# The end of a hybrid decoder layer on eight cores: the norm chain moved ahead of the ple unit, and the last gate columns taken in two halves

## The chip, the cores and the metric

The kernel runs on all 8 NeuronCores of one Trainium2 chip. The metric is the device time in microseconds of the slowest core. The cores share nothing while they run: each one reads its own inputs from memory and writes its own piece of the output.

## The reference, cut to what matters

One decoder layer, 256 tokens, 2048 features, everything in float32. The part that the change touches is the end, from `out` on:

```python
h = rms_norm(x, pre_norm_g[i])
proj = jnp.einsum('bsd,dn->bsn', h, w_in[i])
...
merged = jax.nn.sigmoid(g_a) * y_a + jax.nn.sigmoid(g_b) * y_b
out = jnp.einsum('bsd,de->bse', merged, w_out[i])
x = x + rms_norm(out, post_norm_g[i])
e = jnp.einsum('bsp,pd->bsd', p[i].astype(x.dtype), w_ple[i])
gate = jax.nn.sigmoid(jnp.einsum('bsd,de->bse', x, w_ple_gate[i]))
x = x + gate * e
```

Ahead of it stand the projections (two attention branches with their queries, keys, values and gates) and the attention itself.

## The kernel before, in words

**Tiling.** Four groups of cores take 64 tokens each (OWN), and the two cores of a group take 1024 of the 2048 output features each. All projections of the own tokens are computed by both cores of a group. Keys and values are needed for all 256 tokens.

**The stream of units.** Every weight is read once, in 123 units of 1 MB (128 partitions by 2048 float32, `w_st`, a ring of 10). SP issues one DMA a unit (L372) as soon as the unit ten places back has been used (`unit_done`); the last unit, 122, comes as two DMAs of 512 KB (L376). The order of the units is written out by hand: LIGHT is a list of column blocks of 512, four units each, and HEAVY puts the key and value units (kb, vb, ka, va) at fixed places from 1 to 77. The end of the order is: units 98 to 113 the four blocks of `out` (113 the last of block 3), unit 114 `ple` (both column blocks of w_ple), units 115 to 118 gate block 0, units 119 to 122 gate block 1.

**A unit of a 512-column block** is four matmuls of 512 columns (`halves`, L821): the activations of the own 64 tokens are the stationary operand, the weights stream. Feature tiles of even number go to rows 0 to 63 of the accumulator, those of odd number to rows 64 to 127, and the two halves are added later. A float32 matmul leaves two records in the trace, so a unit is x8. Accumulators are four PSUM banks `acc`, taken round and round (BANK, `take_bank`).

**After a block.** AFTER says behind which unit which task of the block is put, on every engine in the same order, each engine doing its own share: ScalarE evacuates the accumulator into `chunk` (L468); TensorE "folds" it (L893), four matmuls against a folding matrix that add the two halves and turn the 64 rows into columns, into one of two banks `tp`; then ScalarE or VectorE reads `tp`. The two banks are used in turn, in the order of the list T_USES.

**The norm chain.** For each block of `out`: ScalarE squares the folded block into `out_sq` (L499), VectorE multiplies it by the gain into `out_g` (L756), TensorE sums the squares over partitions into `sc` (L899). After block 3: VectorE makes the mean square (L612), POOL raises it to the power -0.5 (L442), VectorE puts it on a diagonal (L616), TensorE spreads it over the partitions into `yv` (L905), VectorE forms x_new in four pieces of 4 feature tiles (L770, L772). A gate unit j waits for piece j of x_new (`xn_ready`). In the kernel before, AFTER puts the fold of out block 3 and all that follows, to new_sum, behind unit 114, together with the eviction and the two folds of the ple blocks (`e`). On TensorE the order is thus: unit 113, unit 114 (ple), fold of out 3, its sums, folds e 0 and e 1, spread, unit 115.

**The end.** Gate block 0 is evacuated behind unit 118, folded behind unit 119; ScalarE takes the tanh (L501), VectorE computes (tanh+1)*e and adds x_new (L779, L781), SP stores 128 KB (L379). Gate block 1 goes the same way behind unit 122.

Of the kernel before, what the change touches and what calls it, by code (L numbers as in the profile page):

```python
# [11 lines left out]
ALU = mybir.AluOpType  # L12
# [5 lines left out]
P = 128  # L18
# [42 lines left out]
HEAVY = {1: ("kb", 0, 0), 5: ("ka", 0, 0), 9: ("vb", 0, 0), 13: ("ka", 1, 0), 18: ("va", 0, 0), 19: ("va", 0, 1),  # L61
         25: ("ka", 2, 0), 30: ("ka", 3, 0), 37: ("va", 1, 0), 38: ("va", 1, 1), 44: ("ka", 4, 0), 50: ("ka", 5, 0),
         56: ("va", 2, 0), 57: ("va", 2, 1), 63: ("ka", 6, 0), 69: ("ka", 7, 0), 76: ("va", 3, 0), 77: ("va", 3, 1)}
LAST_OUT, LAST_GATE = ("out", D_MODEL // N - 1), ("gate", D_HALF // N - 1)


# [11 lines left out]
_bank = 0  # L78
for _c in sorted(LAST, key=LAST.get):
    BANK[_c] = _bank  # L80
    _bank += BANKS_OF.get(_c[0], 1)
U_END = len(UNITS)
GATES = D_HALF // N
PROJECTED = ("qb", "zb", "qa", "za", "ga", "gb")
# [13 lines left out]


for (_what, _n), _u in sorted(LAST.items(), key=lambda item: item[1]):  # L100
    if _what == "out":
        _last = _n == D_MODEL // N - 1
# [3 lines left out]
        _place(_u + (1 if _last else 2), "out_sums", (_what, _n))  # L106
        if _last:
            _place(_u + 1, "out_mean", 0)
    elif _what == "ple":
        _place(_u, "evacuate", ("ple", 0))  # L110
        for _i in range(GATES):
            _place(_u, "fold", ("e", _i))
        _place(_u, "out_scale", 0)
        for _i in range(D_MODEL // N):
            _place(_u, "new_sum", _i)
    elif (_what, _n) == LAST_GATE:
        for _task in ("evacuate", "fold", "result"):
            _place(_u, _task, (_what, _n))
    elif _what in FOLDED:
        _place(_u, "evacuate", (_what, _n))  # L120
# [37 lines left out]
for _u in range(U_END):  # L158
    for _task, _n in AFTER.get(_u, ()):
        if _task == "fold":  # L160
            T_USES.append(_n)
        elif _task in ("rest_sums", "rest_spread", "turn_v", "f_gates", "f_turn", "rotate_q", "rotate_k", "double_k", "probs_t"):
            T_USES.append((_task, _n))
T_INDEX = {use: i for i, use in enumerate(T_USES)}

# [18 lines left out]
def build(nc, w_stream, w_f, x_own, x_rest, p_own, small, out):  # L184
# [8 lines left out]
    with ctx:  # L193
# [89 lines left out]


        w_loaded = [sem(f"w_loaded{i}") for i in range(RING)]
        last_loaded = [sem(f"last_loaded{i}") for i in range(2)]
# [23 lines left out]
        pv_done, y_ready, m_ready = sem("pv_done"), sem("y_ready"), sem("m_ready")  # L310
        out_square, sums_done, out_ms, out_spread = sem("out_square"), sem("sums_done"), sem("out_ms"), sem("out_spread")
        xn_step, xn_ready = sem("xn_step"), sem("xn_ready")
        gate_tanh, gate_step, result_ready, stored = sem("gate_tanh"), sem("gate_step"), sem("result_ready"), sem("stored")

        def piece(i):
# [1 line left out]

        def unit_loaded(eng, u, half):

            if u in (0, U_END - 1):  # L320
                eng.wait_ge((last_loaded if u else first_loaded)[half], 16)
            else:
                eng.wait_ge(w_loaded[u % RING], 16 * (u // RING + (u % RING > 0)))

# [16 lines left out]

        def bank(what, n, i=0):
            return acc[(BANK[what, n] + i) % 4]

        def wide(ap, tiles):

# [8 lines left out]
        @block.sync  # L355
        def _(sp):
            sp.dma_start(own_sb[:, :], x_own).then_inc(x_loaded, 16)
            for i in range(2):
                k = slice(i * KT // 2, (i + 1) * KT // 2)
                sp.dma_start(xr[:, k, :], x_rest[:, k, :]).then_inc(rest_loaded[i], 16)  # L360
            sp.dma_start(small_sb[:, :], small).then_inc(small_loaded, 16)
            for i in range(2):
                c = slice(i * UNIT // 2, (i + 1) * UNIT // 2)
                sp.dma_start(w_st[:, 0, c], w_stream[0, :, c]).then_inc(first_loaded[i], 16)
            for u in range(1, U_END):
                if u == 2:
# [7 lines left out]
            for i in range(2):  # L374
                c = slice(i * UNIT // 2, (i + 1) * UNIT // 2)
                sp.dma_start(w_st[:, (U_END - 1) % RING, c], w_stream[U_END - 1, :, c]).then_inc(last_loaded[i], 16)  # L376
            for n in range(GATES):
                sp.wait_ge(result_ready, n + 1)
                sp.dma_start(out[:, n, :], gated[:, n, :]).then_inc(stored, 16)  # L379
            sp.wait_ge(stored, 16 * GATES)  # L380


        @block.gpsimd
# [62 lines left out]
        def _(act):  # L446
# [59 lines left out]
            def exp(p):  # L506
# [4 lines left out]
                    r_ = act.activation(row[:, 3, p:p + 1], sink_sb[:, p:p + 1], ACT.Exp, bias=row[:, 1, p:p + 1])  # L511
                r_.then_inc(exp_done, 1)

            def task(what, n):
                if what == "evacuate":
                    evacuate(*n)
                elif what == "fold":
                    folded(*n)
                elif what == "trig":
# [58 lines left out]
        def _(dve):  # L578
# [112 lines left out]
            def task(what, n):  # L691
# [76 lines left out]
                elif what == "new_sum":  # L768
                    k = slice(n * CT, (n + 1) * CT)
                    dve.tensor_tensor(x_new[:, k, :], out_g[:, k, :], wide(yv[:, 0:OWN], CT), ALU.mult).then_inc(xn_step, 1)  # L770
                    dve.wait_ge(xn_step, n + 1)
                    dve.tensor_tensor(x_new[:, k, :], x_new[:, k, :], x_sb[:, k, :], ALU.add).then_inc(xn_ready, 1)  # L772
                elif what == "result":
                    n = n[1]
                    k = slice(n * CT, (n + 1) * CT)
                    v = tiled(gated[:, n, :])
                    t_read(dve, ("e", n))
                    dve.wait_ge(gate_tanh, n + 1)
                    dve.scalar_tensor_tensor(out=v, in0=v, scalar=1.0, in1=eT[:, k, :], op0=ALU.add, op1=ALU.mult).then_inc(gate_step, 1)  # L779
# [37 lines left out]
        def _(pe):  # L817
# [22 lines left out]
            def unit(u):  # L840
                what, n, j = UNITS[u]
                units = UNITS_OF.get(what, 4)
                if j == 0:
                    take_bank(what, n, BANKS_OF.get(what, 1))
                if what in FOLDED:
                    if what in PROJECTED:
                        pe.wait_ge(own_ready, 1)
# [7 lines left out]
                    else:  # L855
                        pe.wait_ge(y_ready, (2 if what == "ya" else 0) + j + 1)
                        lhs, k0 = yT, SWA_PAIRS if what == "ya" else 0
                    for i in range(UK):
                        if i % 2 == 0:
                            unit_loaded(pe, u, i // 2)  # L860
# [95 lines left out]
            def task(what, n):  # L956
                if what == "fold":
# [3 lines left out]
                    pe.wait_ge(evacuated, evacuations(*src) + (n[1] if n[0] == "e" else 0))  # L961
                    pe.wait_ge(const_ready, 4 + 2 * SWA_KV)
                    turn_chunk(t_bank(n), chunk[:, f % FOLD_RING, :]).then_inc(t_done, 1)
                elif what == "rest_sums":
                    t_free(pe, (what, n))
                    pe.wait_ge(pair_sums, 8)
# [47 lines left out]
                elif what == "out_sums":  # L1014
                    pe.wait_ge(out_square, n[1] + 1)
                    sums(sc[0:OWN, 0:1], out_sq, range(n[1] * CT, (n[1] + 1) * CT)).then_inc(sums_done, 1)
                elif what == "out_scale":
                    pe.wait_ge(diagonal_ready, 2)
                    spread(yv[:, 0:OWN], diagonal[0:OWN, :]).then_inc(out_spread, 1)
                elif what == "scores":  # L1020
                    scores(n)
                elif what == "probs_t":
# [20 lines left out]
def stream(w_in, w_o_fox, w_o_swa, w_out, w_ple, w_ple_gate, features, own):  # L1043
# [5 lines left out]
    for what, n, j in UNITS:  # L1049
# [16 lines left out]
        elif what == "out":  # L1066
            units.append(cut(features(features(w_out)[rows].T).T[:, n * N:(n + 1) * N], UK))
        elif what == "gate":
            units.append(cut(features(w_ple_gate)[rows, own][:, n * N:(n + 1) * N], UK))
# [68 lines left out]
```

## Time and profile before

| | us |
|---|---|
| timed runs, median (lowest to highest) | 441.4 (413.76 to 447.92) |
| the profiled execution, its own time | 410.88 |
| its span on the slowest core, core 1 | 409.0 |
| spans of the eight cores | 401.1 to 409.0 |
| busy in the span: TensorE, ScalarE, VectorE, GpSimd | 367.3, 104.7, 101.7, 30.4 |
| DMA, mean over the span | 323 GB/s, 132.10 MB |

All rows of the trace are from that one execution, on core 1 unless they say otherwise. Times are from the start of the span. PE is TensorE's matmuls, PEld its weight loads, DVE VectorE, ACT ScalarE, POOL GpSimd, SP the queue that issues the DMAs. Matmul records end some 0.17 us later than the next one can start. PEclk is the share of the full TensorE clock (2.4 GHz) that was granted.

### The profile page before, as it was taken

To read this page: it belongs to the slowest core of one execution; us is meant where nothing else is said; L and a number is where in the kernel's file an instruction comes from. 1 tells how busy PE (TensorE), PEld (TensorE's weight loads), DVE (VectorE), ACT (ScalarE), POOL (GpSimd) and SP (SyncE) were. 2 spreads that over 40 slices of the span, in tenths; PEclk is the share of its full clock that TensorE was granted. 3 is DMA by queue.
4 is the path that set the end of the run, shared out by engine and by line. 5 is a ranking of instruction groups with operands and counts; after the bars stand their busy time and mean duration, and the time that the engine had idled before them with its cause. 6 is when DMAs were issued, how large, how long until landed. Compare 5 with 4: busy or idle time off the path is not lost.

```text
span 409.0 us, 5464 instructions; the slowest of 8 cores (401.1 to 409.0 us)
## 1 busy us (share of the span) xinstructions
PE 367.3 (90%) x2236; PEld 216.4 (53%) x2236; DVE 101.7 (25%) x238; ACT 104.7 (26%) x222; POOL 30.4 (7%) x36
## 2 busy tenths in 40 slices
PE   0295999999999999999999999999999977767895
PEld 0174865667467468474759466568434423323532
DVE  3558042360413250412050202050000200000301
ACT  4814045071413341313150313241111100000200
POOL 3895000000000000000000000000000000000000
PEclk9997899999999999999999999999999999999789
DMA  7999999999999998999999999999999999999990
GB/s 211 324 332 340 349 343 345 342 314 339 344 341 338 323 345 264 300 316 303 335 345 344 286 325 346 344 333 349 346 345 342 328 333 349 344 342 349 345 346 32
DMA packets 19175, 132.10 MB, mean 323 GB/s; under 512 B 2128, under 2 KB 2640, under 8 KB 3664
## 3 DMA queue, kind: packets, MB, share of 16 engines
q1 hardware_dynamic: 19152, 131.76, 95.2%
q8 instruction: 18, 0.29, 0.4%
q14 instruction: 5, 0.04, 0.0%
HBM read 131.49 MB, written 0.26 MB: 322 GB/s over the span
## 4 chain that ended last, share of the span: by engine, by line
PE 78%; DMA 15%; POOL 2%; DVE 2%; issue 1%; ACT 1%; DVEq 0%; POOLq 0%
PE acc L821 38%; DMA w_st<-w_stream 14%; PE acc L825 9%; PE acc L826 9%; PE acc L827 8%; PE tp L893 6%; POOL chunk L421 2%; DMA own_sb<-x_own 1%; PE sc L915 1%; PE sc L925 1%; PE yv L952 1%; PE tp L989 1%; PE tp L1026 1%; DVE window L589 1%; PE yv L942 1%
## 5 line engine op out<-in xcount | busy, mean ns | idle before, releaser
L821 PE MATMUL acc<-w_st,h_own 128*64 128x512 f32 x512 | 121.3, 607 | 0.0
L821 PEld LDWEIGHTS acc<-w_st,h_own 128*64 128x64 f32 x512 | 33.6, 138 | 56.5 <-issue 54.2
L825 PE MATMUL acc<-hT,w_hi 128*128 128x256 f32 x160 | 47.6, 297 | 4.3 <-DVE w_lo L583 4.3
L583 DVE TENSOR_TENSOR w_lo<-w_st,w_hi 128x512 fp32r<-128x512 f32 x72 | 45.8, 698 | 12.8 <-ACT w_hi L453 12.7
L826 PE MATMUL acc<-hT,w_hi 128*128 128x256 f32 x160 | 46.1, 288 | 0.0
L827 PE MATMUL acc<-hT,w_lo 128*128 128x256 f32 x160 | 45.9, 287 | 0.0
L821 PE MATMUL acc<-w_st,gates 128*64 128x512 f32 x128 | 31.0, 601 | 13.1 <-DMA w_st<-w_stream 12.1
L893 PEld LDWEIGHTS tp<-fold,chunk 128*128 128x128 f32 x256 | 30.9, 191 | 21.9 <-issue 21.9
L453 ACT ACTIVATE w_hi<-w_st 128x512 fp32r<-128x512 f32 x72 | 39.3, 619 | 12.1 <-DMA w_st<-w_stream 6.6
L825 PEld LDWEIGHTS acc<-hT,w_hi 128*128 128x128 f32 x160 | 31.6, 198 | 9.8 <-issue 9.8
L825 PE MATMUL acc<-w_hi,hT 128*128 128x256 f32 x128 | 36.6, 286 | 0.0
L826 PE MATMUL acc<-w_lo,hT 128*128 128x256 f32 x128 | 36.0, 281 | 0.0
L827 PE MATMUL acc<-w_hi,hT 128*128 128x256 f32 x128 | 36.0, 281 | 0.0
L893 PE MATMUL tp<-fold,chunk 128*128 128x64 f32 x256 | 34.7, 279 | 0.7 <-issue 0.7
L826 PEld LDWEIGHTS acc<-hT,w_hi 128*128 128x128 f32 x160 | 31.7, 198 | 0.2 <-issue 0.2
L827 PEld LDWEIGHTS acc<-hT,w_lo 128*128 128x128 f32 x160 | 31.6, 198 | 0.0
L821 PE MATMUL acc<-w_st,yT 128*64 128x512 f32 x128 | 29.6, 599 | 0.0
L468 ACT ACTIVATE chunk<-acc 128x512 f32<-128x512 f32 x16 | 9.4, 597 | 75.7 <-PE acc L821 75.7
L825 PEld LDWEIGHTS acc<-w_hi,hT 128*128 128x128 f32 x128 | 24.1, 189 | 2.8 <-issue 2.8
L821 PEld LDWEIGHTS acc<-w_st,gates 128*64 128x64 f32 x128 | 9.1, 136 | 29.5 <-issue 21.6
L826 PEld LDWEIGHTS acc<-w_lo,hT 128*128 128x128 f32 x128 | 24.1, 189 | 0.0
L827 PEld LDWEIGHTS acc<-w_hi,hT 128*128 128x128 f32 x128 | 24.1, 189 | 0.0
(143 smaller groups left out, 247.5 us busy)
## 6 DMA issues: line engine op xcount, KB each, us to landing
w_st<-w_stream SPq DMA_DIRECT2D x121, 1024.0 KB, 13.4
w_st<-w_stream SPq DMA_DIRECT2D x4, 512.0 KB, 19.2
xr<-x_rest SPq DMA_DIRECT2D x2, 768.0 KB, 9.0
own_sb<-x_own SPq DMA_DIRECT2D x1, 538.5 KB, 5.6
small_sb<-small SPq DMA_DIRECT2D x1, 256.0 KB, 10.3
out_y<-gated SPq DMA_DIRECT2D x2, 128.0 KB, 1.8
values_mem<-w_f SPq DMA_DIRECT2D x1, 64.0 KB, 13.0
p_sb<-p_own SPq DMA_DIRECT2D x1, 64.0 KB, 13.6
```

The costliest lines, as they stand in the source:

```text
L421: pool.tensor_tensor(square[:, 0:half, :], square[:, 0:half, :], square[:, half:2 * half, :], ALU.add).then_inc(pair_sums, 1)
L453: act.activation(w_hi[:, h % PARTS, piece(i)], w_st[:, u % RING, piece(i)], ACT.Copy).then_inc(hi_ready, 1)
L468: act.activation(chunk[:, f % FOLD_RING, :], bank(what, n, i)[:, :], ACT.Copy, scale=scale).then_inc(evacuated, 1)
L583: dve.tensor_tensor(w_lo[:, u % RING, piece(i)], w_st[:, u % RING, piece(i)], w_hi[:, h % PARTS, piece(i)].bitcast(F32), ALU.subtract).the ...
L589: dve.tensor_scalar(window[:, :], key_sb[:, :], col[:, 1:2], MASKED, ALU.is_le, ALU.mult).then_inc(mask_step, 1)
L821: return pe.matmul(out_[rows, :], lhs, w_st[:, u % RING, cols], start=first, stop=last)
L825: pe.matmul(out_, lhs[0], rhs[0], start=start, stop=False)
L826: pe.matmul(out_, lhs[0], rhs[1], start=False, stop=False)
L827: return pe.matmul(out_, lhs[1], rhs[0], start=False, stop=stop)
L893: r_ = pe.matmul(out_[:, i * OWN:(i + 1) * OWN], src[:, i * P:(i + 1) * P], fold[:, :], start=True, stop=True)
L915: r_ = pe.matmul(sc[a * OWN:(a + 1) * OWN, 0:SEQ], qbT[rows, p, :], kbT[rows, p // (SWA_PAIRS // SWA_KV), :], start=True, stop=True)
L925: pe.matmul(sc[:, 0:SEQ], log_f_rows[:, t, :, :].rearrange("p a s -> p (a s)"), neg_tri[:, t, :], start=(t == 0), stop=False)
```

## The change

It has four parts. (1) The tasks of out block 3, fold to new_sum, are put behind unit 113, ahead of unit 114. (2) The spread moves out of the task list into the ple unit: TensorE does the two matmuls of the first ple block, waits for the diagonal, spreads, and does the two of the second. (3) The folds of e 0 and e 1 move behind unit 116. (4) Gate block 1 goes into two banks of 256 columns each. In units 119 to 121 each feature tile is multiplied with both column halves in turn; unit 122's weights are laid out anew, first all of column half 0, then all of half 1, and come in three DMAs (512, 256 and 256 KB). Each half has its own eviction (256 columns), fold (two matmuls), tanh, two VectorE operations and store (64 KB).

```diff
+LAST_PARTS, LN = 2, N // 2
+LT = LN // P
+LAST_PIECES = (0, UNIT // 2, 3 * UNIT // 4, UNIT)
...
+    if (_what, _n) == LAST_OUT:
+        for _task in ("evacuate", "fold", "out_gain", "out_sums"):
+            _place(_u, _task, (_what, _n))
+        _place(_u, "out_mean", 0)
+        _place(_u, "out_scale", 0)
+        for _i in range(D_MODEL // N):
+            _place(_u, "new_sum", _i)
...
     elif _what == "ple":
         _place(_u, "evacuate", ("ple", 0))
         for _i in range(GATES):
-            _place(_u, "fold", ("e", _i))
-        _place(_u, "out_scale", 0)
-        for _i in range(D_MODEL // N):
-            _place(_u, "new_sum", _i)
+            _place(_u + 2, "fold", ("e", _i))
     elif (_what, _n) == LAST_GATE:
-        for _task in ("evacuate", "fold", "result"):
-            _place(_u, _task, (_what, _n))
+        for _i in range(LAST_PARTS):
+            _place(_u, "last", _i)
```

SP, ScalarE and VectorE:

```diff
+            for i, (c0, c1) in enumerate(zip(LAST_PIECES, LAST_PIECES[1:])):
+                sp.dma_start(w_st[:, (U_END - 1) % RING, c0:c1], w_stream[U_END - 1, :, c0:c1]).then_inc(last_loaded[i], 16)
...
+            for i in range(LAST_PARTS):
+                c = slice(i * LT * OWN, (i + 1) * LT * OWN)
+                sp.wait_ge(part_ready, i + 1)
+                sp.dma_start(out[:, GATES - 1, c], gated[:, GATES - 1, c]).then_inc(stored, 16)
...
+            def last_evacuate(i):
+                if i == 0:
+                    f = len(FOLDS)
+                    act.wait_ge(t_done, T_INDEX[FOLDS[f - FOLD_RING]] + 1)
+                act.wait_ge(part_done, i + 1)
+                act.activation(last_chunk[:, i * LN:(i + 1) * LN], bank(*LAST_GATE, i)[:, 0:LN], ACT.Copy).then_inc(part_out, 1)
+
+            def last_gate(i):
+                act.wait_ge(t_done, T_INDEX["last", i] + 1)
+                c = slice(i * LT * OWN, (i + 1) * LT * OWN)
+                act.activation(gated[:, GATES - 1, c], t_bank(("last", i))[:, 0:LT * OWN], ACT.Tanh, scale=0.5).then_inc(part_tanh, 1)
...
+                elif what == "last":
+                    last_evacuate(n)
+                    if n:
+                        for i in range(LAST_PARTS):
+                            last_gate(i)
...
+                elif what == "last":
+                    k = slice((GATES - 1) * CT + n * LT, (GATES - 1) * CT + (n + 1) * LT)
+                    v = tiled(gated[:, GATES - 1, n * LT * OWN:(n + 1) * LT * OWN])
+                    if n == 0:
+                        t_read(dve, ("e", GATES - 1))
+                    dve.wait_ge(part_tanh, n + 1)
+                    dve.scalar_tensor_tensor(out=v, in0=v, scalar=1.0, in1=eT[:, k, :], op0=ALU.add, op1=ALU.mult).then_inc(part_step, 1)
+                    dve.wait_ge(part_step, n + 1)
+                    dve.tensor_tensor(v, v, x_new[:, k, :], ALU.add).then_inc(part_ready, 1)
```

TensorE:

```diff
+                    if u == U_END - 1:
+                        pe.wait_ge(last_loaded[0], 16)
+                        for q in range(LAST_PARTS):
+                            for i in range(UK):
+                                if q and i % 2 == 0:
+                                    pe.wait_ge(last_loaded[1 + i // 2], 16)
+                                k = UK * j + i
+                                at_ = (q * UK + i) * LN
+                                r_ = halves(bank(what, n, q)[:, 0:LN], lhs[:, k, :], u, slice(at_, at_ + LN), i, False,
+                                            k >= UK * units - 2)
+                            r_.then_inc(part_done, 1)
+                        return
+                    if (what, n) == LAST_GATE:
+                        unit_loaded(pe, u, 0)
+                        for i in range(UK):
+                            k = UK * j + i
+                            for q in range(LAST_PARTS):
+                                r_ = halves(bank(what, n, q)[:, 0:LN], lhs[:, k, :], u, slice(i * N + q * LN, i * N + (q + 1) * LN), i,
+                                            k < 2, False)
+                        r_.then_inc(unit_done, 1)
+                        return
...
                             r_ = halves(bank(what, n, c), p_sb[:, k, :], u, slice(k * D_HALF + c * N, k * D_HALF + (c + 1) * N), k,
                                         True, True)
+                        if c == 0:
+                            pe.wait_ge(diagonal_ready, 2)
+                            spread(yv[:, 0:OWN], diagonal[0:OWN, :]).then_inc(out_spread, 1)
...
+                elif what == "last":
+                    if n:
+                        pe.wait_ge(gate_tanh, GATES - 1)
+                    else:
+                        t_free(pe, (what, n))
+                    pe.wait_ge(part_out, n + 1)
+                    for i in range(LT):
+                        at_ = n * LN + i * P
+                        r_ = pe.matmul(t_bank((what, n))[:, i * OWN:(i + 1) * OWN], last_chunk[:, at_:at_ + P], fold[:, :],
+                                       start=True, stop=True)
+                    r_.then_inc(t_done, 1)
```

## Rows read from the trace of the kernel before

**Rows 1.** The page: granted clock and DMA share of the span's 40 slices, in tenths
```profile
PEclk9997899999999999999999999999999999999789
DMA  7999999999999998999999999999999999999990
```

**Rows 2.** Spans of the cores and mean granted TensorE clock: the slowest
```profile
core 1: 409.0 us, clock 0.982
```

**Rows 3.** Chain that ended last, core 1: start us, us, engine, what, line
```profile
378.29 1.94 PE acc L821 x8
380.23 1.05 PE tp L893 x8
...
381.74 0.63 PE sc L899 x8
382.36 1.93 PE tp L893 x16
384.29 0.44 PE yv L905 x2
...
385.75 11.53 PE acc L821 x40
397.27 1.03 PE tp L893 x8
398.31 5.30 PE acc L821 x24
...
404.35 1.09 PE tp L893 x8
...
406.41 0.42 DVE gated L781
```

**Rows 4.** Issues of units 115-121; 118, 119, 121 and 122 alone; us to landing
```profile
L372 SPq DMA_DIRECT2D w_st<-w_stream x7: 327/328/328, 352.4 to 371.1; - x7
...
DMA to landing us min/median/max: 27.6/28.5/28.8
...
L372 SPq DMA_DIRECT2D w_st<-w_stream x1: 328/328/328, 362.0 to 362.0; - x1
...
DMA to landing us min/median/max: 28.3/28.3/28.3
...
L372 SPq DMA_DIRECT2D w_st<-w_stream x1: 327/327/327, 365.3 to 365.3; - x1
...
DMA to landing us min/median/max: 28.5/28.5/28.5
...
L372 SPq DMA_DIRECT2D w_st<-w_stream x1: 328/328/328, 371.1 to 371.1; - x1
...
DMA to landing us min/median/max: 27.6/27.6/27.6
...
L376 SPq DMA_DIRECT2D w_st<-w_stream x2: 328/1032/1735, 374.3 to 374.6; - x2
...
DMA to landing us min/median/max: 25.7/26.1/26.5
```

**Rows 5.** Stretches of core 1: us, busy by engine, PEclk, DMA share, GB/s
```profile
380.30:384.40 4.10, 3.63 (x34) 3.41 (x34) 0.82 (x3) 1.82 (x5) 0.54 (x1) 1.00 1.01 354
384.40:391.30 6.90, 5.88 (x16) 2.04 (x18) 3.12 (x8) 0.31 (x1) 0.00 (x0) 0.51 0.99 335
```

**Rows 6.** Timeline of core 1: start us, us, engine, line, operation [idle before]
```profile
377.37 0.60 ACT L468 ACTIVATE chunk<-acc 128x512 f32<-128x512 f32 x1 [7.79 <-PE acc L821]
...
378.29 1.94 PE L821 MATMUL acc<-w_st,p_sb 128*64 128x512 f32 x8 [0.95 <-DMA w_st<-w_stream]
...
382.63 0.54 POOL L442 TENSOR_TENSOR r_col<-r_col,exponent 64x1 f32<-64x1 f32 x1 [173.59 <-DVE r_col L612]
383.20 0.25 DVE L616 TENSOR_SCALAR diagonal<-ident,r_col 64x64 f32<-64x64 f32 x1 [0.65 <-POOL r_col L442]
...
384.77 0.42 DVE L770 TENSOR_TENSOR x_new<-out_g,yv 128x256 f32<-128x256 f32 x1 [1.32 <-PE yv L905]
```

**Rows 7.** Timeline of TensorE, core 1, round 174 us
```profile
174.24 0.45 PE L942 MATMUL yv<-probsT,vb 128*64 128x64 f32 x8
```

**Rows 8.** ScalarE by form: line, shapes, count, busy us, mean ns, idle before
```profile
L468 ACT ACTIVATE chunk<-acc 128x512 f32<-128x512 f32 x16 | 9.4, 597 | 75.7 <-PE acc L821 75.7
...
L501 ACT ACTIVATE gated<-tp 128x256 f32<-128x256 f32 x2 | 0.8, 383 | 3.4 <-PE tp L893 3.4
```

**Rows 9.** VectorE by form: the same columns
```profile
L709 DVE TENSOR_TENSOR kbT<-tp,eT 128x512 f32<-128x512 f32 x1 | 0.7, 692 | 1.2 <-PE tp L1012 1.2
```

**Rows 10.** The page: issues of the stores, KB each, us to landing
```profile
out_y<-gated SPq DMA_DIRECT2D x2, 128.0 KB, 1.8
```

More of the change, by code:

```diff
@@ L80 @@
     BANK[_c] = _bank
-    _bank += BANKS_OF.get(_c[0], 1)
+    _bank += LAST_PARTS if _c == LAST_GATE else BANKS_OF.get(_c[0], 1)
 U_END = len(UNITS)
@@ L100 @@
 for (_what, _n), _u in sorted(LAST.items(), key=lambda item: item[1]):
-    if _what == "out":
-        _last = _n == D_MODEL // N - 1
+    if (_what, _n) == LAST_OUT:
[5 more added lines that the diff above has]
+            _place(_u, "new_sum", _i)
+    elif _what == "out":
         _place(_u, "evacuate", (_what, _n))
@@ L105 @@
         _place(_u + 1, "out_gain", (_what, _n))
-        _place(_u + (1 if _last else 2), "out_sums", (_what, _n))
-        if _last:
-            _place(_u + 1, "out_mean", 0)
+        _place(_u + 2, "out_sums", (_what, _n))
     elif _what == "ple":
@@ L161 @@
             T_USES.append(_n)
-        elif _task in ("rest_sums", "rest_spread", "turn_v", "f_gates", "f_turn", "rotate_q", "rotate_k", "double_k", "probs_t"):
+        elif _task in ("last", "rest_sums", "rest_spread", "turn_v", "f_gates", "f_turn", "rotate_q", "rotate_k", "double_k", "probs_t"):
             T_USES.append((_task, _n))
@@ L285, in build @@
         w_loaded = [sem(f"w_loaded{i}") for i in range(RING)]
-        last_loaded = [sem(f"last_loaded{i}") for i in range(2)]
+        last_loaded = [sem(f"last_loaded{i}") for i in range(len(LAST_PIECES) - 1)]
         hi_ready, lo_ready, unit_done = sem("hi_ready"), sem("lo_ready"), sem("unit_done")
@@ L312, in build @@
         xn_step, xn_ready = sem("xn_step"), sem("xn_ready")
+        part_done, part_out = sem("part_done"), sem("part_out")
+        part_tanh, part_step, part_ready = sem("part_tanh"), sem("part_step"), sem("part_ready")
         gate_tanh, gate_step, result_ready, stored = sem("gate_tanh"), sem("gate_step"), sem("result_ready"), sem("stored")
@@ L318, in unit_loaded @@
         def unit_loaded(eng, u, half):
-            if u in (0, U_END - 1):
-                eng.wait_ge((last_loaded if u else first_loaded)[half], 16)
+            if u == 0:
+                eng.wait_ge(first_loaded[half], 16)
             else:
@@ L343, in bank @@
             return acc[(BANK[what, n] + i) % 4]
+        last_chunk = chunk[:, len(FOLDS) % FOLD_RING, :]
         def wide(ap, tiles):
@@ L372, in _ @@
                     sp.dma_start(w_st[:, u % RING, :], w_stream[u]).then_inc(w_loaded[u % RING], 16)
[L374 to L377, printed above, removed]
+            for i, (c0, c1) in enumerate(zip(LAST_PIECES, LAST_PIECES[1:])):
+                sp.dma_start(w_st[:, (U_END - 1) % RING, c0:c1], w_stream[U_END - 1, :, c0:c1]).then_inc(last_loaded[i], 16)
+            for n in range(GATES - 1):
                 sp.wait_ge(result_ready, n + 1)
                 sp.dma_start(out[:, n, :], gated[:, n, :]).then_inc(stored, 16)
-            sp.wait_ge(stored, 16 * GATES)
+            for i in range(LAST_PARTS):
+                c = slice(i * LT * OWN, (i + 1) * LT * OWN)
+                sp.wait_ge(part_ready, i + 1)
+                sp.dma_start(out[:, GATES - 1, c], gated[:, GATES - 1, c]).then_inc(stored, 16)
+            sp.wait_ge(stored, 16 * (GATES - 1 + LAST_PARTS))
         @block.gpsimd
@@ L843, in unit @@
                 if j == 0:
-                    take_bank(what, n, BANKS_OF.get(what, 1))
+                    take_bank(what, n, LAST_PARTS if (what, n) == LAST_GATE else BANKS_OF.get(what, 1))
                 if what in FOLDED:
@@ L1016, in task @@
                     sums(sc[0:OWN, 0:1], out_sq, range(n[1] * CT, (n[1] + 1) * CT)).then_inc(sums_done, 1)
-                elif what == "out_scale":
-                    pe.wait_ge(diagonal_ready, 2)
-                    spread(yv[:, 0:OWN], diagonal[0:OWN, :]).then_inc(out_spread, 1)
                 elif what == "scores":
@@ L1068, in stream @@
         elif what == "gate":
-            units.append(cut(features(w_ple_gate)[rows, own][:, n * N:(n + 1) * N], UK))
+            block = features(w_ple_gate)[rows, own][:, n * N:(n + 1) * N]
+            if len(units) == U_END - 1:
+                units.append(np.concatenate([cut(block[:, q * LN:(q + 1) * LN], UK) for q in range(LAST_PARTS)], axis=1))
+            else:
+                units.append(cut(block, UK))
         else:
```

## The prediction

> **What bounds the kernel now.** I read the page first. DMA is at nine tenths or more in all slices of the span but the first and the last [rows 1]: the weights stream in without a break, and for most of the span nothing but bytes sets the time. The change moves no byte of that stream: every weight DMA is issued by 374.6 us, the last behind the release of unit 112, and the first instruction that the change touches runs at 377 us. So only the last 32 us can differ. The slowest core is core 1 [rows 2], and its trace is used throughout.
>
> Next, the chain that ended last, from 378.29 us [rows 3]. The reader is to see that it holds no DMA after the ple unit (114): TensorE is on it through 64+16 matmul records, two folds and the norm chain, to 403.61 (the last record's end; fold starts at 404.35). Then I asked when the last units land, issue plus time to landing: unit 115 at 352.4+28.8 = 381.2, 118 at 362.0+28.3 = 390.3, 119 at 365.3+28.5 = 393.8, 121 at 371.1+27.6 = 398.7, the two halves of unit 122 at 400.0 and 374.6+26.5 = 401.1 [rows 4]. TensorE ends 2.5 us behind the last byte. The end is bound by TensorE's lateness, which has two sources: the norm chain (gate units start at 385.75 although unit 115 had landed at 381.2), and the clock: 1.00 until 384.4, then 0.51, that is 1.2 instead of 2.4 GHz, until 391.3 [rows 5]. A unit of eight 512-column records takes 1.72 us at the high level (5.30 us for 24 records, less 0.17 of latency), twice that at the low one. Behind the last matmul stand eviction, fold, tanh, two adds and a store: 409.0-403.6 = 5.4 us.
>
> **The norm chain, moved ahead of the ple unit.** Unit 113's eviction ends at 377.37+0.60 = 377.97 [rows 6]. Before, its fold waited behind the ple unit until 380.23, and the ple unit for its landing until 378.29 (0.95 idle). Now the fold starts 0.08 behind the eviction, at 378.05. From fold start (380.23 in the chain, by the records 380.16) to the start of the sums was 1.58 us, so sums at 379.63, ending at 380.26 (0.63). Before, mean, power and diagonal then needed until 383.20+0.25 = 383.45, that is 1.09 us behind the sums' end at 382.36 [rows 3, 6]; now until 381.35. In that gap TensorE runs the first half of the ple unit, 4 records, 0.86 us, to 381.1, landed long before. The spread starts 0.1 behind the diagonal, at 381.45, and lasts 0.51: 381.96. From there to the first gate matmul was 385.75-384.73 = 1.02 us, two VectorE operations of 0.42 and hand-overs; the second half of the ple unit (0.86) fits below it. The gate starts at 382.98 instead of 385.75: **2.77 us sooner**. Of the 2.1 us that the sums gain, 0.95 is the old DMA wait of the ple unit filled; the 1.93 us of the two e folds no longer stand between the sums and the spread. That work isn't gone: it returns behind the second gate unit. VectorE now queues at the mean and the spread without older work behind it, and the power on POOL follows 173.59 us of idleness; both are free.
>
> **The gate units, one by one, at the high clock** (0.14 from landing to the first matmul, as unit 114 has it, or right behind the unit before; 116, 117 and 120 land between their neighbours, 2.5 to 3.4 apart). 115: 382.98 to 384.70. 116 (near 384.2): to 386.42. e folds: 1.93 to 388.4. 117: to 390.1. 118 (landed 390.3): 390.44 to 392.2. From here TensorE waits for bytes. 119 landed 393.8: starts 393.9.
>
> **Last columns in halves, units 119 to 121.** Each 512-column matmul becomes two of 256 with the same weights, now twice in succession on the same 64 output rows. Today the records run in pairs, one for rows 0 to 63 and one for 64 to 127, a pair every 0.43 us (5.30/12). With two matmuls in succession on one half, it matters whether the other half's start beside them. The nearest row is yv at L942: four records on one half, then four on the other, x8 in 0.45 us; the sums at L899, eight records on one half, take 0.63 [rows 3, 7]. Less the 0.22 of a last record that is four steps of 0.058 against seven: the halves ran beside each other though four records apart in program order. So I take 1.8 us a unit (1.72 if all is hidden; 3.42 if the records all follow one another, 16 at 0.214). 119 to 395.7, fold of gate 0 (1.03) to 396.7, 120 (lands between 393.8 and 398.7, near 396.2) to 398.5, 121 (landed 398.7) 398.85 to 400.6. Unit 122 lies column half by column half, alternating as before: 0.86 to 401.5, 0.86 to 402.3, its last two records past the landing of 401.1. Last record's end, with 0.17 latency, 402.47 against 403.61: **1.14 us**.
>
> The Trainium skill ("TensorE: Matmul & The Clock Gate", section "Measured speedup vs the span model") says that matmuls start and end strictly in program order. By that rule four records of a same-half couple and its neighbour would fill three steps instead of two; the 0.45 us of the yv row would have been 0.57. The trace speaks against it, but the row has 64 columns and not 256, so it stays a rival (A).
>
> **The tail.** Eviction 128x512 to 128x256: 0.597 to 0.383. Fold 8 to 4 records: the 8 in 1.09 us are spaced 0.11, so 0.45 less. Tanh 128x256 (0.383) to 128x128 and two VectorE operations (0.42, 128x512 0.692) to 128x128: by the slopes 0.11 and twice 0.13 less [rows 3, 8, 9]. Together **1.04 us**; between 0.66, if the narrow tanh and adds cost the same, and 1.28, if they halve. The first half's fold (0.45) runs while the second is evicted (0.38+0.1), its tanh and adds while the second is folded; uncovered they would cost up to 0.45. The stores become 64 KB each; 128 KB landed in 1.8 us [rows 10], and I book no gain (0 to 0.2). The third piece of the weight DMA: SP spends 0.33 to 1.7 us on an issue, 25 us ahead of the landing: nothing.
>
> **Sum.** 1.14+1.04 = 2.2 us. The profiled execution took 410.88 us for its span of 409.0: it becomes 408.7. That is 0.5%. The timed runs before were 413.76, 441.4 and 447.92, and no row tells why two stand 30 us above the profiled one; nothing in the change touches that. On the median shown, the forecast is 441.4-2.2 = **439.2 us**.
>
> **Rivals.**
> A. *The couples on one half stay in order*: three steps of 0.214 for four records, 2.57 us for units 119 to 121. 119 to 396.5, fold 397.5, 120 to 400.1, 121 to 402.6, 122 to 404.5 with latency: TensorE loses 0.9, the tail gives 1.04: -0.1 us. For: nothing on this engine at 256 columns shows otherwise. Against: yv.
> B. *The clock still falls.* Before, it fell at 384.4, 4.2 us behind the last 512-column record, with only folds, sums and spread between, and it fell on all eight cores at this place (mean 0.79 to 0.89 from 376 to 392 us on each; core 1 in [rows 5]). Now such work runs without a break only from 377.4 to 380.3, then come four 512-column records, and four more at 381.6. If it falls at the gate's start: 3.3 us lost over 6.6 us, unit 116 to 389.8, folds 391.8, 117 to 393.5, 118 to 395.3, 119 to 397.1, fold, 120 to 399.9, 121 to 401.7, 122 to 403.6: -1.0 us.
> C. *Slower than before*: the records of units 119 to 121 don't run beside each other at all. 3.42 us a unit: 119 to 397.3, fold 398.3, 120 to 401.7, 121 to 405.2, 122 to 407.1: 3.5 lost, 1.04 gained, **+2.4 us**. It decides from 2.6 us a unit upward, since 3 units, fold and unit 122 behind 393.9 then pass 404.65. Against it: yv, and the pairs of every unit today. With B it would be +3.8.
> D. *TensorE is ahead everywhere*, and the last landing alone counts: 401.1+0.14, one pair step of 0.43 for two 256-column matmuls, latency: 401.9. -1.7-1.04 = -2.8 us.
> That the change doesn't do what it says is no case: the fold of the last output block can't be held, its bank and chunk are free.
>
> **How the numbers follow.** Forecast 0.58 (408.7 on the profiled scale, own range 408.1 to 409.4); A 0.14, B 0.16, C 0.05, D 0.07: 410.8, 409.9, 413.3, 408.1. All lie within 2%, 8.2 us, which is about what a measurement of this kernel can tell from no change. The range for a median of runs must hold what the runs before already span, 410.9 to 447.9, less 2.8 below or plus 1 above: 407 to 449. The width is that of the runs shown, not of the change, for which -3 to +3.8 holds all. That a comparison comes out beyond 2% can come only from this scatter: 0.11 faster, 0.05 slower, 0.84 within.
>
> **What would show it right or wrong.** Right: the out_sq of the last block ahead of the ple matmuls, near 379.2 us; spread near 381.5; first gate matmul near 383; clock 1.00 throughout 380 to 392; DMA as releaser of TensorE at units 118, 119 and 121; units 119 to 121 at 1.7 to 1.9 us with records still in pairs; 4.3 to 4.4 us from the last matmul to the end. A shows as 2.6 us a unit, C as 3.4, B as a clock of 0.5 behind 383 us. A gate start later than 384 or a tail above 4.8 us would break the sum itself.

## The result, and the profile after

The changed kernel took 410.53 us (median of 16 runs) against 413.33 for the kernel before (16 runs as well), and the ratio of the two is **0.9946, 95% interval 0.992 to 0.9972**. The change makes the kernel faster by half a per cent, 2.2 us (1.2 to 3.3). Of the 16 times of the kernel before, 13 lie between 410.71 and 414.87 and three between 437 and 448, which the ratio leaves out as disturbed; the median of 441.4 that the prediction was put on came from three runs, two of which were such ones.

The profiled execution of the changed kernel took 410.81 us, its span is 409.0 us. That is the span of before to the tenth, so the spans alone show no gain: another core is the slowest now, and its stream of weights ended later. The page (granted clock and DMA share in 40 slices) and the list of cores:

```profile
PEclk9998999999999999999998999998999999999699
DMA  7999999999999998989999999999999999999993
```

```profile
core 1: 402.0 us, clock 0.984
...
core 6: 409.0 us, clock 0.970
```

In place of [rows 1, 2]: DMA is full up to the last slice, as before, and the clock still has its dip in the slice that holds the norm chain. Core 1, slowest of before at 409.0, now ends at 402.0; core 6 ends at 409.0. What has to be compared is therefore not the span but, core by core, two stretches: from the last weight landing to the end of the last matmul record (called lateness below), and from there to the end of the span (the tail). On core 6 the landings of unit 122's three pieces, and the chain that ended last, start us and us:

```profile
L383 SPq DMA_DIRECT2D w_st<-w_stream x3: 328/1974/3012, 374.3 to 376.7; - x3
...
DMA to landing us min/median/max: 26.9/28.0/28.3
```

```profile
371.72 29.36 DMA w_st<-w_stream
...
401.21 3.69 PE acc L858 x32
404.91 0.60 PE tp L1033 x4
...
405.53 0.28 ACT gated L535
...
405.91 0.30 DVE gated L807
...
406.77 0.29 DVE gated L809
```

In place of [rows 3, 4]: unit 121, issued at 371.72, lands at 401.08, and the chain goes back to it, a DMA; before there was none in the whole end. The last piece lands at 376.7+26.9 = 403.6, the last matmul record ends at 404.91. Lateness 1.3 us, against 2.4 on core 1 of before. Tail 409.0-404.9 = 4.1 us, against 5.4. The last addition starts at 406.77 and takes 0.29, so it ends 2.15 us behind the last matmul record, where before it was 406.41+0.42-403.61 = 3.2 [rows 3]; from there to the end of the span it is 2.0 us against 2.2. The timeline of the same core, in place of [rows 6]:

```profile
378.23 1.08 PE L954 MATMUL tp<-fold,chunk 128*128 128x64 f32 x8 [0.73 <-issue]
379.34 0.38 ACT L510 ACTIVATE out_sq<-tp 128x256 f32<-128x256 f32 x1 [1.21 <-PE tp L954]
...
381.54 0.68 PE L966 MATMUL yv<-diagonal,ones 64*128 64x64 f32 x2
...
383.91 5.60 PE L858 MATMUL acc<-w_st,x_new 128*64 128x512 f32 x16
...
389.44 2.00 PE L954 MATMUL tp<-fold,chunk 128*128 128x64 f32 x16
...
397.89 2.00 PE L858 MATMUL acc<-w_st,x_new 128*64 128x256 f32 x16
...
401.21 3.69 PE L858 MATMUL acc<-w_st,x_new 128*64 128x256 f32 x32 [1.33 <-DMA w_st<-w_stream]
404.14 0.39 ACT L530 ACTIVATE chunk<-acc 128x256 f32<-128x256 f32 x1 [5.76 <-PE acc L858]
...
404.94 0.38 ACT L530 ACTIVATE chunk<-acc 128x256 f32<-128x256 f32 x1 [0.42 <-PE acc L858]
```

The fold of the last out block starts at 378.23, 0.1 behind the eviction; the spread at 381.54; gate units at 383.91; the e folds at 389.44, behind unit 116. The narrow matmuls of unit 119 are 16 records in 2.00 us, and the 32 of units 121 and 122 take 3.69: less 0.17 for the last record that is 1.76 us a unit. TensorE waits 1.33 us for unit 121. Clock, in place of [rows 5], on core 6, and over one stretch on two other cores (us, busy by engine, PEclk, DMA share, GB/s):

```profile
377.50:381.10 3.60, 2.40 (x20) 1.63 (x20) 0.57 (x2) 0.98 (x2) 0.43 (x1) 1.00 1.01 341
381.10:387.90 6.80, 6.67 (x18) 2.19 (x18) 3.36 (x9) 1.08 (x2) 0.10 (x1) 0.50 1.00 336
```

```profile
core 0: us, PE busy (x) PEld busy (x) DVE busy (x) ACT busy (x) POOL busy (x), PEclk, DMA share, GB/s
376.00:392.00 16.00, 12.93 (x74) 6.18 (x74) 3.94 (x11) 2.84 (x6) 0.54 (x1) 1.00 0.99 341
...
core 4: us, PE busy (x) PEld busy (x) DVE busy (x) ACT busy (x) POOL busy (x), PEclk, DMA share, GB/s
376.00:392.00 16.00, 14.79 (x78) 6.74 (x76) 3.94 (x11) 2.83 (x6) 0.54 (x1) 0.89 1.00 343
```

On core 6 it fell from 1.00 to 0.50, the 1.2 GHz level, at 381.1, and stayed there for 6.8 us. It fell on cores 4, 5 and 7 too, for 3.4, 6.8 and 3.4 us, and not on 0 to 3 (core 0 has 1.00 over the whole stretch). On all four it fell while records of the first half of the ple unit were running, so the second half took 1.6 to 1.8 us instead of 0.9, and the gate started 6.4 to 6.6 us behind the last out matmul (6.42 on core 6); on cores 0 to 3 it was 5.50. Before it was 8.0 to 8.7 on all eight. The stores of the last two halves (KB each, us to landing), in place of [rows 10]:

```profile
out_y<-gated SPq DMA_DIRECT2D x2, 64.0 KB, 1.5
```

### The profile page after: what moved, and what is told of

It reads as the page before. It is cut to its first block, busy times and chain, and to the rows that moved or that the text cites. A ratio compares the mean times of both kernels' runs of the same rounds, so it can differ in the third digit from the quotient of the medians.

```text
span 409.0 us, 5535 instructions; the slowest of 8 cores (402.0 to 409.0 us)
## 1 busy us (share of the span) xinstructions
PE 372.7 (91%) x2268; PEld 221.8 (54%) x2268; DVE 100.4 (25%) x240; ACT 105.2 (26%) x224; POOL 30.2 (7%) x36
## 4 chain that ended last, share of the span: by engine, by line
PE 77%; DMA 18%; DVE 2%; SPq 1%; ACT 0%; issue 0%; DVEq 0%
PE acc L858 37%; DMA w_st<-w_stream 18%; PE acc L862 9%; PE acc L863 9%; PE acc L864 9%; PE tp L954 6%; PE sc L976 1%; PE sc L986 1%; PE yv L1013 1%; PE tp L1061 1%; PE tp L1095 1%; PE yv L1003 1%; PE sc L989 1%; DVE causal L616 0%; DVE w_f_pair L745 0%; DVE w_lo L611 0%
## 5 line engine op out<-in xcount | busy, mean ns | idle before, releaser
L858 PE MATMUL acc<-w_st,h_own 128*64 128x512 f32 x512 | 123.2, 615 | 0.0
L862 PE MATMUL acc<-w_hi,hT 128*128 128x256 f32 x128 | 37.8, 295 | 0.0
L864 PE MATMUL acc<-w_hi,hT 128*128 128x256 f32 x128 | 37.1, 290 | 0.0
L863 PE MATMUL acc<-w_lo,hT 128*128 128x256 f32 x128 | 37.1, 290 | 0.0
L862 PEld LDWEIGHTS acc<-w_hi,hT 128*128 128x128 f32 x128 | 25.7, 201 | 2.8 <-issue 2.8
L863 PEld LDWEIGHTS acc<-w_lo,hT 128*128 128x128 f32 x128 | 25.7, 201 | 0.0
L864 PEld LDWEIGHTS acc<-w_hi,hT 128*128 128x128 f32 x128 | 25.7, 201 | 0.0
```

What stands on the lines that cost most here:

```text
L858: return pe.matmul(out_[rows, :], lhs, w_st[:, u % RING, cols], start=first, stop=last)
L862: pe.matmul(out_, lhs[0], rhs[0], start=start, stop=False)
L863: pe.matmul(out_, lhs[0], rhs[1], start=False, stop=False)
L864: return pe.matmul(out_, lhs[1], rhs[0], start=False, stop=stop)
```

## The experiments

Theory: the weight stream sets the end; what the change gives is the tail, 1.1 to 1.3 us, and what TensorE's lateness can still give back, 0.3 us on average. Rival: the 1.9 to 2.9 us by which the gate starts sooner come through to the end. All ratios are to the kernel before, run on the same chip beside each; e1, e2, e3 and e5 ran on one chip, e4, e4b, e6 and e7 on another. Lateness, tail and gate start are read from each core's chain and DMA rows of one execution, as shown for core 6; low, mean and high of eight cores. The last column is another reading of the time: the mean span of the eight cores over all runs that the ratio counts, less that of the kernel before beside it, with two standard errors; for the changed kernel the spans of before were not kept.

| kernel | ratio (95%) | gate start behind last out matmul | lateness: low, mean, high | tail | clock fell in the chain | mean span, change |
|---|---|---|---|---|---|---|
| before | 1 | 8.0 to 8.7 | 1.12, 1.52, 2.42 | 5.4 | 8 cores | 0 |
| changed | 0.9946 (0.992 to 0.9972) | 5.5 to 6.6 | 0.81, 1.19, 1.35 | 4.1 | 4 | - |
| e1 chain alone | 0.9996 (0.9972 to 1.002) | 5.5 to 6.4 | 1.12, 1.20, 1.32 | 5.4 | 1 | -0.2 ± 0.6 |
| e2 halves alone | 0.9945 (0.9925 to 0.9966) | 8.1 to 9.3 | 0.79, 1.42, 2.14 | 4.1 | 8 | -1.8 ± 0.5 |
| e3 unit 121 split | 0.9941 (0.9919 to 0.9964) | 5.5 to 6.6 | 0.70, 0.76, 0.81 | 4.1 | 3 | -1.5 ± 1.1 |
| e5 gaps filled | 0.9949 (0.9929 to 0.997) | 5.5 | 0.82, 1.22, 1.36 | 4.1 | 0 | -1.3 ± 0.6 |
| e4 chain 1 us longer | 0.9966 (0.9948 to 0.9983) | 6.3 to 7.2 | 0.74, 1.12, 1.66 | 4.1 | 5 | -1.1 ± 0.5 |
| e4b chain 3 us longer | 1.0002 (0.9987 to 1.0018) | 7.8 to 8.7 | 0.83, 1.76, 3.23 | 4.1 | 8 | -0.1 ± 0.5 |
| e6 split and fill | 0.9954 (0.9935 to 0.9973) | 5.5 | 0.71, 0.78, 0.83 | 4.1 | 0 | -1.6 ± 0.4 |
| e7 split, chain late | 0.9976 (0.9951 to 1.0002) | 8.3 to 9.8 | 0.75, 1.21, 2.18 | 4.1 | 8 | -1.1 ± 0.5 |

In nine of the ten profiled executions the slowest core is the one whose last weights landed last, as the theory asks; in the tenth, e4b, it is the one with the highest lateness.

**e1, the moved chain alone.** The kernel before with the new places of the out, ple and e tasks and the spread in the ple unit:

```diff
 before.py -> e1
+    if (_what, _n) == LAST_OUT:
+        for _task in ("evacuate", "fold", "out_gain", "out_sums"):
+            _place(_u, _task, (_what, _n))
...
-            _place(_u, "fold", ("e", _i))
+            _place(_u + 2, "fold", ("e", _i))
...
+                        if c == 0:
+                            pe.wait_ge(diagonal_ready, 2)
+                            spread(yv[:, 0:OWN], diagonal[0:OWN, :]).then_inc(out_spread, 1)
```

> The kernel before with the moved norm chain, the spread inside the ple unit and the later e folds alone; gate block 1 stays whole. My theory: the weight stream sets the end, and TensorE's lateness behind the last landing is what the moved chain can give back. Gate units should start 5.5 to 6.5 us behind the end of the last out matmul instead of 8.0 to 8.7, and the last matmul record should end 1.1 to 1.4 us behind the last weight landing on every core (before: 1.1 on the best core, 2.4 on core 1, mean 1.5), with the tail unchanged at 5.4 us. Time 0.3 us less on average, 1 us at most: ratio 0.997 to 1.000. Rival: the 2.2 to 3 us of the chain come through to the end, ratio 0.993 to 0.995, and the last matmul ends less than 0.5 us behind the last landing.

The ratio is 0.9996: no gain that can be measured, though the gate starts 5.5 us behind the last out matmul on seven of eight cores. The chain of its slowest core, 7, and its last two weight DMAs:

```profile
399.82 3.65 PE acc L822 x16
...
404.20 1.09 PE tp L897 x8
...
406.26 0.42 DVE gated L782
```

```profile
L377 SPq DMA_DIRECT2D w_st<-w_stream x2: 327/1252/2177, 374.3 to 374.7; - x2
...
DMA to landing us min/median/max: 26.7/27.1/27.5
```

TensorE started on unit 121 when it had landed, ran 16 records in 3.65 us and ended at 403.47, 1.3 us behind the landing at 374.7+27.5 = 402.2. The sooner gate start has turned into waiting for bytes. The rival asked for a ratio of 0.993 to 0.995 and a lateness below 0.5; the interval starts at 0.9972 and the lowest lateness is 1.12, so it falls.

**e2, the halves alone.** The changed kernel with the tasks and the spread back at their old places:

```diff
 after.py -> e2
-    if (_what, _n) == LAST_OUT:
-        for _task in ("evacuate", "fold", "out_gain", "out_sums"):
-            _place(_u, _task, (_what, _n))
...
+            _place(_u, "fold", ("e", _i))
-            _place(_u + 2, "fold", ("e", _i))
...
-                        if c == 0:
-                            pe.wait_ge(diagonal_ready, 2)
-                            spread(yv[:, 0:OWN], diagonal[0:OWN, :]).then_inc(out_spread, 1)
```

> The kernel before with gate block 1 in two column halves alone (its DMA pieces, evictions, folds and stores with it); the norm chain stays behind the ple unit. My theory: the tail from the last matmul's end to the end of the span is 4.1 us instead of 5.4, the gate start stays 8.0 to 8.7 us behind the last out matmul, and the lateness behind the last landing stays at 1.1 to 2.5 us, so 1.0 to 1.3 us less: ratio 0.9970 to 0.9975, the larger share of the whole change. Rival: the narrow matmuls of units 119 to 121 eat it, because TensorE has no slack there while the chain is late: 16 records in more than 2.2 us, lateness above 3 us on the late cores, ratio 1.000 or more.

The ratio is 0.9945, as that of the whole change. It lies outside the 0.9970 to 0.9975 expected, and the upper end of its interval, 0.9966, just misses them, so the traces (tail 1.25 us shorter, lateness 0.1) account for 1.35 of a measured 2.3 (1.4 to 3.1) us. What the rest is, or whether it is scatter, stays open. The mean span is 1.8 us shorter, with two standard errors of 0.5, which does hold the 1.35. That a ratio can be off by so much shows in e7 below, which has the same late chain and the same halves, with unit 121 split besides, and came to 0.9976. Chain and last DMAs of its slowest core, 1:

```profile
377.57 1.94 PE acc L857 x8
...
384.95 11.73 PE acc L857 x48
...
397.71 5.38 PE acc L857 x48
403.10 0.60 PE tp L1029 x4
...
404.96 0.29 DVE gated L808
```

```profile
L382 SPq DMA_DIRECT2D w_st<-w_stream x3: 328/1580/3034, 373.8 to 375.8; - x3
...
DMA to landing us min/median/max: 25.3/26.0/26.2
```

Here TensorE never waits from 384.95 on: 48 narrow records, of units 120 to 122, in 5.38 us, where before 24 wide ones took 5.30 [rows 3]. So the halves cost TensorE 0.1 us over three units, even where nothing hides them. It ends 2.0 us behind the landing at 375.8+25.3 = 401.1, and the kernel gains all the same, by its tail.

**e3, unit 121 in two DMAs.**

```diff
 after.py -> e3
+                if u == U_END - 2:
+                    for i in range(2):
+                        c = slice(i * UNIT // 2, (i + 1) * UNIT // 2)
+                        sp.dma_start(w_st[:, u % RING, c], w_stream[u, :, c]).then_inc(next_loaded[i], 16)
...
+                            if u == U_END - 2 and i % 2 == 0:
+                                pe.wait_ge(next_loaded[i // 2], 16)
```

> The changed kernel with unit 121 also coming in two DMAs of 512 KB, TensorE starting on each as it lands. My theory: in the changed kernel TensorE starts on unit 121 only when all of it is there, some 2.5 us before the last byte, and then has 3.7 us of matmuls, so it ends 1.3 us behind the last landing; with the split it ends 0.7 to 0.9 us behind it, 0.5 us less than the changed kernel, ratio 0.9930 to 0.9940 to the kernel before. Rival: the lateness comes from the narrow matmuls' own throughput or from the wait for the last pieces, and stays at 1.3 us: ratio 0.9946 as the change.

Lateness is 0.70 to 0.81 us on all eight cores instead of 0.81 to 1.35: on this point the trace decides for the theory. What set the end of TensorE on most cores of the changed kernel was the size of the last but one unit, a single DMA. (Cores 5 and 7 had 0.81 and 0.83 without the split: there unit 121 landed 3.4 and 3.2 us ahead of the last byte, on the others 2.5.) The slowest core, 7:

```profile
373.13 27.89 DMA w_st<-w_stream
...
401.16 1.95 PE acc L863 x16
403.11 0.60 PE tp L1041 x4
```

```profile
L388 SPq DMA_DIRECT2D w_st<-w_stream x3: 2106/2616/3007, 373.1 to 377.9; - x3
...
DMA to landing us min/median/max: 24.4/25.9/27.9
```

The last landing is 377.9+24.4 = 402.3, the last matmul record ends at 403.11. The chain goes back to the first half of unit 122, landed at 401.0. The 0.4 us on average are too little to show in the time: 0.9941 against 0.9946, with intervals of 0.002 to each side. The ratio lies a hair outside the 0.9930 to 0.9940 expected.

**e5, the gaps filled.** Two matmuls of 256 columns into the bank of gate 0, which is overwritten later, ahead of the last out fold and of its sums:

```diff
 after.py -> e5
+            def keep_busy():
+                pe.wait_ge(evacuated, evacuations("out", 2))
+                for i in range(2):
+                    pe.matmul(bank("gate", 0)[i * OWN:(i + 1) * OWN, 0:N // 2], h_own[:, i, :], h_own[:, 0:N // 2 // OWN, :],
+                              start=True, stop=True)
...
+                    if n == LAST_OUT:
+                        keep_busy()
```

> The changed kernel with four extra matmuls of 256 columns, two while TensorE waits for the eviction of the last out block and two while it waits for its squares; their output is overwritten. My theory: the granted clock stays at 1.00 from 376 to 392 us on every core (in the changed kernel it fell on five of eight cores), the gate starts 5.5 us behind the last out matmul on all of them, and the time doesn't change against the changed kernel, since TensorE waits for unit 121 on the fallen cores too: ratio 0.994 to 0.996 to the kernel before. Rival: the fallen clock costs the slowest core what the price of the low level says, 1 us and more: ratio 0.991 to 0.992. A third: the clock falls all the same, and the extra matmuls do nothing.

The clock stays up on all eight cores; core 6 stands for them:

```profile
core 6: us, PE busy (x) PEld busy (x) DVE busy (x) ACT busy (x) POOL busy (x), PEclk, DMA share, GB/s
376.00:392.00 16.00, 13.88 (x80) 6.46 (x80) 3.94 (x11) 2.83 (x6) 0.54 (x1) 1.00 0.99 336
```

The gate starts 5.5 us behind the last out matmul everywhere, the lateness is 1.22 on average as it was 1.19, and the ratio is 0.9949 against 0.9946. The fallen clock costs the changed kernel nothing that can be measured at its end; of its four cores with a fallen clock two, 5 and 7, had the lowest lateness. (The expectation counts a fifth core as fallen; on core 1 it fell and rose again ahead of the chain.)

**e4 and e4b, a longer chain.** Three and nine memsets of 128x256 on GpSimd ahead of the power:

```diff
 after.py -> e4 (e4b: 9 of them, on three buffers in turn)
             pool.wait_ge(out_ms, 1)
+            for i in range(3):
+                pool.memset(idle[:, i, :], 0.0).then_inc(idle_step, 1)
```

> The changed kernel with three memsets of 128x256 on GpSimd ahead of the power of the norm chain, some 0.9 us more in the chain. My theory: TensorE waits 0.8 to 3.6 us for bytes in the gate units of the changed kernel, so a gate start 0.9 us later (6.4 to 7.5 us behind the last out matmul) is taken up by those waits, and the lateness behind the last landing stays at 0.8 to 1.4 us: the time is that of the changed kernel, ratio 0.993 to 0.997. Rival: the chain's length reaches the end one for one, lateness 2.1 us, ratio 0.997 or more.

> The same with nine memsets, some 3 us more. My theory: here the slack is used up, since the clock falls on every core in so long a stretch without wide matmuls and the two e folds now come behind the gate start: gate start 8.5 to 9.5 us behind the last out matmul, lateness 2 to 3.7 us on most cores, so 1 to 2.4 us more than the changed kernel: ratio 0.997 to 1.001. Rival: the byte stream covers this too, lateness 1.3 us, ratio 0.9945.

Parts of the chains of the slowest cores, 5 of e4 and 4 of e4b:

```profile
381.54 0.50 POOL idle L456 x2
...
383.56 6.64 PE acc L862 x20
...
403.95 0.60 PE tp L1037 x4
```

```profile
379.79 1.83 POOL idle L458 x7
...
383.65 6.62 PE acc L864 x20
390.27 1.93 PE tp L960 x16
...
398.59 5.38 PE acc L864 x48
```

With some 0.8 us more the mean lateness is 1.12, no worse than the 1.19 of the changed kernel; one core, at 1.66, is outside what was expected. On core 5 the slack is just used up: gate at 383.56, from there no wait for bytes, and the end 1.33 behind the landing. The ratio of 0.9966 doesn't separate theory and rival; the lateness does, for the theory. With 2.4 us more the gain is gone, 1.0002. On core 4 the gate units run 20 records in 6.62 us at the low level from 383.65 on, the e folds come behind them, and TensorE ends 3.2 us behind the last landing. Three cores are above 2 us and not most, so the mean, 1.76, came out lower than expected. This is where the length of the chain begins to decide. But the traces don't account for the whole loss: lateness 0.24 above the kernel before and a tail 1.25 shorter would still leave 1.0 us of gain, and the mean span shows 0.1. Some 0.3 us of the time lie outside the spans of the cores: time less slowest span is 2.1 to 2.2 us in all ten runs of e4b, and 1.7 to 1.9 in the other kernels. The rest, some 0.6 us by these numbers, stays open.

**e6, split and fill together.** The edits of e3 and e5 in one kernel.

> The changed kernel with unit 121 in two DMAs and the four extra matmuls together. My theory: the clock stays high, TensorE waits for bytes on all cores and ends 0.7 to 0.85 us behind the last landing on every one of them, tail 4.1: the same as the split alone within the measurement, ratio 0.992 to 0.995. Rival: without the fallen clock another 0.3 us or more comes off, ratio below 0.992.

Lateness 0.71 to 0.83 us on every core at a clock that never fell, and ratio 0.9954 (0.9935 to 0.9973), where the rival asked for less than 0.992. Nothing more comes off, the rival falls.

**e7, split, with the chain late.** e2 with the split of e3.

> The column halves and unit 121 in two DMAs, but with the norm chain behind the ple unit as in the kernel before. My theory: here the moved chain is missed, since TensorE is late on most cores: lateness 0.8 to 2.2 us, mean 1.3 to 1.5, against 0.76 with the moved chain, so 0.6 us more on average than the changed kernel with the split: ratio 0.9945 to 0.996. Rival: the chain's place makes no difference even then: lateness 0.7 to 0.8 on all cores, ratio 0.994.

The chain of its slowest core, 5:

```profile
384.84 11.72 PE acc L862 x48
...
397.59 5.38 PE acc L862 x48
402.97 0.60 PE tp L1037 x4
```

TensorE runs without a wait from 384.84 to 402.97, behind its last landing at 401.07 by 1.9 us. Lateness is 1.21 on average against 0.76 in e3 and 0.78 in e6, two cores at 1.9 and above: less than the 1.3 expected, but a gap of 0.4 us. The ratio, 0.9976, missed the 0.9945 to 0.996 expected. Against e3 the times point the same way as the lateness, though the intervals overlap by 0.0013; against e6, on the same chip, the mean span is 0.5 us longer, which is the gap in lateness, with two standard errors of 0.5. Against e2, which differs by the split alone, the ratio is higher and not lower, so these times can't carry the conclusion by themselves. What the lateness says is that the moved chain is worth some 0.4 us once the last units come in smaller pieces; while they don't, it is worth the 0.3 us of e1, too little to be measured.

## Why the prediction was right or wrong

- **The step that failed is the last of the sum: "On the median shown, the forecast is 441.4-2.2 = 439.2 us".** The sum had been made against an execution of 410.88 us and gave 408.7. I then moved it to a median of three runs, of which two were of another kind, and the text itself said that no row explained them. The number on record is 29 us from the 410.53 measured and 6% above the 413.33 of before, and the range of 407 to 449 holds the time only because it was stretched over both. What the argument had was a ratio, 408.7/410.88 = 0.9947; the measured one is 0.9946.
- **That this ratio agrees is in part luck.** It was made of 1.14 us of TensorE's end and 1.04 of tail. e1 shows the first to be nothing that can be measured (0.9996, at most 1.1 us by its interval; 0.3 us by the mean lateness, 1.52 to 1.20). The fault is one of selection: the working took core 1, the slowest of one execution, whose lateness of 2.42 us was the highest of eight, where the mean was 1.52 and the best 1.12. On such a core the step came out as worked: lateness 1.28 forecast (402.47-401.19), 1.29 to 1.35 measured on six cores. But in the next execution another core is the slowest, mostly for the sake of its stream. e2 is the other side: the halves alone came to the same ratio, 0.9945. What the traces account for is 1.25 us of tail and 0.33 of lateness, 1.6 of the 2.2 us measured; the rest is within the interval of 1.2 to 3.3.
- **Norm chain.** 2.77 us sooner was forecast; with the clock up it was 5.50 against 8.36, 2.9 us, and 1.9 on the four cores where the clock fell. Order and hand-overs came as worked out.
- **Narrow matmuls.** 1.8 us a unit forecast, 1.76 measured. The 16 records of unit 119 in 2.00 us, against 1.94 for eight wide ones [rows 3], leaves no room for rival A's 2.57 us or C's 3.42. The Trainium skill ("TensorE: Matmul & The Clock Gate", section "The mechanism") has matmuls start and end strictly in program order. This trace does not agree: by that order the unit would take the 2.57 us of rival A, so records for the other 64 output rows must have started beside those ahead of them in the program, four records apart, as the yv row had it. The records don't name their output rows; this is read from the spacing.
- **Rival B, the clock,** was given 0.16 and came true on four of eight cores. Its price at the end was not the 1.2 us that it had over the forecast, but nothing that can be measured (e5): a slower TensorE only shortened its waits for bytes.
- **Tail.** 1.04 us forecast, 1.25 measured. Eviction, fold, tanh and adds are as sized: 3.2 to 2.15 us, 1.07 together. The term at fault is the store, booked at nothing: from the last addition to the end of the span it was 0.2 us less, and 64 KB landed in 1.5 us where 128 KB took 1.8 [rows 10].
- **Rival D**, TensorE in time everywhere, had 0.07. In the form that DMA stands at the head of the chain it is what happened on core 6, though not with its 401.9 us: the time between a landing of 1 MB and the matmuls on it had been left out there. Its lateness of 0.8 us came true on cores 5 and 7, and with unit 121 split, on all eight (0.70 to 0.81, e3).

## What to carry to other kernels

Where a stream of bytes sets the pace, work moved forward on an engine becomes waiting unless that engine is late at the very end: read how far its last instruction is behind the last landing, on every core and not on the slowest alone, before booking the move. What follows the last byte counts in full on every core: taking the last columns in halves brought it from 5.4 to 4.1 us, whatever the chain did. The size of the last but one transfer decided how late the engine was (1.19 to 0.76 us), though that was too little to show in the time. Make a forecast as a ratio to the execution that was read, and put it on no other number.

## What the runs showed of the hardware that was not expected

The clock fell while TensorE was running wide matmuls: on core 6 it came at 381.1 us, when the last of the four 512-column records of the first ple block had started, at 380.7, and before they had ended. Whether it came differed from core to core in one execution (4 of 8), on one program. Over three kernels with this chain (changed, e1, e3) it came on 8 of 24 cores; with 0.4 us of 256-column records more in each of two gaps it came on none of 16 (e5, e6).

Two matmuls in succession on one 64-row half of the output and two on the other run pairwise beside each other at 256 columns, a pair each 0.21 us, at hardly a price over the strictly alternating order: 5.38 us for 48 records in e2, two units of three in that order, against 5.30 for 24 of double width.
